# VectorE instead of ScalarE copies the raw queries out of PSUM in a gated delta-rule layer

### What is the reference?

```python
h = rmsnorm(x, norm_in_w)
proj = h @ w_in
qkv, z_g, b_g, a_g, gate_b, gate_c, h_c, z_c = jnp.split(proj, split_at, axis=-1)
qkv = jax.nn.silu(causal_depthwise_conv(qkv, conv_qkv_w))
q, k, v = jnp.split(qkv, 3, axis=-1)
q = l2norm(q.reshape(shp)) * (GDN_HEAD_DIM ** -0.5)
k = l2norm(k.reshape(shp))
beta = jax.nn.sigmoid(b_g)
g = -jnp.exp(A_log) * jax.nn.softplus(a_g + dt_bias)
o = gated_delta_rule_chunked(q, k, v, g, beta)
o = rmsnorm(o, gdn_norm_w) * jax.nn.silu(z_g.reshape(shp))
y_c = gate_b * (causal_depthwise_conv(gate_c * h_c, conv_w) + conv_b) * jax.nn.silu(z_c)
x = x + jnp.concatenate([o, y_c], axis=-1) @ w_out
```

### What was edited?

The copy of the raw queries is taken out of ScalarE's order, where it stood behind the copy of the raw keys, and put into VectorE's, behind the two spreads of the unit two before (nominal times 6.2 and 6.9 in a unit of 20) and ahead of the first state update (7.2) and the scaled values (7.4). Its waits are the same: the bank is full, and the tail of the block before is in place.

```diff
@@ scalar: project(n)
                 yield T * n + PROJ["k"] + 3.3
                 shifted("k")
-                yield T * n + PROJ["q"] + 3.3
-                shifted("q")
                 yield T * n + CONV["k"] + 2.3
                 wait_full(act, ("Ck", n))
@@ vector: gram(n)
                 hd, r = divmod(n, 4)
                 h = slice(4 * r, 4 * r + 4)
+                yield T * n + PROJ["q"] + 3.8
+                wait_full(dve, ("Pq", n))
+                if n:
+                    dve.wait_ge(tail_ok, 3 * n + 2)
+                taken(("Pq", n), dve.tensor_copy(out=xp["q"][:, 3:515], in_=bank(("Pq", n))[:, :]))
                 yield T * n + TURN_K + 0.9
                 key = ("KT", n)
```

### What did one profiled run look like?

How to read it: one execution, slowest core, us unless ns; L and a number is a source line. 1 busy time by engine, 2 the same in 40 slices (tenths; PEclk the granted TensorE clock), 3 DMA queues, 4 the chain that set the end, 5 groups by cost and what they waited for, 6 DMA issues and landing times.

```text
span 1106.1 us, 22764 instructions; the slowest of 8 cores (1096.4 to 1106.1 us)
## 1 busy us (share of the span) xinstructions
PE 973.9 (88%) x5445; PEld 630.9 (57%) x5445; DVE 561.2 (51%) x1414; ACT 584.7 (53%) x1122; POOL 584.1 (53%) x1437
## 2 busy tenths in 40 slices
PE   1376899899999999999998999879499999999997
PEld 0243677676766767767776676764144444444443
DVE  2533465655656556566565665534134444533333
ACT  4645567777677776777767768532022222222222
POOL 1205777777777877777876877604144444330000
PEclk9998899999999999999999999659699999999999
DMA  9602222222222222222222222008802222104443
GB/s 207 181 23 46 55 45 50 48 49 57 45 50 48 51 56 47 48 47 51 55 48 44 50 51 46 21 2 167 137 14 42 35 43 36 25 1 139 152 153 109
DMA packets 86493, 71.21 MB, mean 64 GB/s; under 512 B 39232, under 2 KB 72800, under 8 KB 86368
## 3 DMA queue, kind: packets, MB, share of 16 engines
q1 hardware_dynamic: 65808, 48.75, 16.2%
q0 software_dynamic: 20560, 21.01, 13.3%
HBM read 71.80 MB, written 18.94 MB: 82 GB/s over the span
## 4 chain that ended last, share of the span: by engine, by line
PE 61%; issue 10%; DVE 9%; DMA 8%; ACT 6%; POOL 3%; SPq 2%; DVEq 0%; ACTq 0%; POOLq 0%
PE p_pb L733 18%; PE p_pb L748 10%; PE p_pb L646 9%; PE p_pb L580 8%; PE p_pb L593 5%; DMA s_wbuf<-wsg 3%; PE p_pb L606 3%; DVE s_td L1055 3%; DVE s_Xf L1011 2%; PE p_pb L618 2%; ACT s_kq L822 1%; DMA scr_x<-s_Xf 1%; SPq L356 1%; DMA s_Xb<-scr_x 1%; PE p_pb L701 1%
## 5 line engine op out<-in xcount | busy, mean ns | idle before, releaser
L733 PE MATMUL p_pb<-s_hT,s_wbuf 128*128 128x512 bf16 x1024 | 225.9, 384 | 16.0 <-DMA s_wbuf<-wsg 16.0
L580 PE MATMUL p_pb<-s_hT,s_wbuf 128*128 128x512 bf16 x768 | 225.1, 391 | 0.6 <-DVE s_AQ L1034 0.6
L481 POOL TENSOR_TENSOR s_tw<-s_Xb,s_UVb 32x15 f32<-32x15 f32 (+7 forms) x480 | 144.5, 301 | 81.9 <-DMA s_Xb<-scr_x 28.2
L484 POOL TENSOR_TENSOR s_UVb<-s_UVb,s_tw 32x15 f32<-32x15 f32 (+7 forms) x480 | 149.5, 311 | 70.0 <-POOL s_tw L481 1.7
L733 PEld LDWEIGHTS p_pb<-s_hT,s_wbuf 128*128 128x128 bf16 x1024 | 101.1, 99 | 140.7 <-issue 22.9
L525 POOL TENSOR_TENSOR s_acc<-s_Bsb,s_acc 128x512 f32<-128x512 f32 x32 | 40.5, 1264 | 132.0 <-DVE s_xp L1131 132.0
L580 PEld LDWEIGHTS p_pb<-s_hT,s_wbuf 128*128 128x128 bf16 x768 | 63.0, 99 | 48.3 <-issue 9.7
L1120 DVE TENSOR_TENSOR s_xp<-p_pb,s_Csb 128x512 f32<-128x512 f32 x32 | 22.1, 692 | 125.6 <-PE p_pb L733 88.7
L1067 DVE TENSOR_TENSOR s_UV<-s_UVc,s_diagm 128x512 fp32r<-128x512 f32 x64 | 43.5, 720 | 66.4 <-DMA s_UVc<-scr_uv 65.9
L1082 DVE TENSOR_TENSOR s_W<-s_W,p_pb 128x512 fp32r<-128x512 f32 x64 | 43.9, 686 | 52.8 <-PE p_pb L646 52.2
L606 PE MATMUL p_pb<-s_hT,s_wbuf 128*128 128x512 bf16 x256 | 70.4, 384 | 0.0
(11 more groups left out here) (160 smaller groups left out, 2269.4 us busy)
## 6 DMA issues: line engine op xcount, KB each, us to landing
s_wbuf<-wsg POOLq DMA_DIRECT2D x64, 256.0 KB, 4.8
s_xt<-x SPq DMA_DIRECT2D x16, 512.0 KB, 8.9
s_Grow<-scr_g SPq DMA_DIRECT2D x32, 256.0 KB, 3.4
scr_x<-s_Xf SPq DMA_DIRECT2D x32, 256.0 KB, 2.3
s_xr<-x SPq DMA_DIRECT2D x16, 512.0 KB, 4.8
y<-s_yt SPq DMA_DIRECT2D x16, 512.0 KB, 3.7
s_wo<-wout POOLq DMA_DIRECT2D x4, 1024.0 KB, 26.1
scr_uv<-s_UVb SPq DMA_DIRECT2D x32, 64.0 KB, 1.7
```

Source lines behind the costliest of these rows:

```text
L481: own.up(pool.tensor_tensor(out=tw[:, 0:i, i:16], in0=x[:, 0:i, i:i + 1].to_broadcast([32, i, 16 - i]), in1=u[:, i:i + 1, i:16].to_broadca ...
L484: own.up(pool.tensor_tensor(out=u[:, 0:i, i:16], in0=u[:, 0:i, i:16], in1=tw[:, 0:i, i:16], op=ALU.subtract))
L580: i = pe.matmul(bank(key)[:, :], lhsT=w[:, c, col[s]:col[s] + 128], rhs=hT[:, c, blk(tb)], start=(c == 0), stop=(c == 7))
L733: i = pe.matmul(bank(key)[:, :], lhsT=wbuf[n % 2][:, ch, col:col + 128], rhs=hT[:, ch, blk(tb)], start=(ch == 0), stop=(ch == 7))
```

### How fast was the old version?

| what | value |
| --- | --- |
| median of 3 runs | 1114.22 us (1111.05 to 1115.5) |
| profiled execution | 1107.84 us, span of its slowest core 1106.1 us |
| busy share of the span: PE, DVE, ACT, POOL | 88%, 51%, 53%, 53% |
| from 130 to 690 us (560 us): PE, DVE, ACT, POOL busy | 520.69, 339.41, 406.14, 419.53 us |
| granted TensorE clock in that stretch | 1.00 |

### Did it help?

New time over old: 1.0061, so slower.

The changed kernel takes 1120.95 us (median) where the kernel before takes 1114.22: a ratio of 1.0061, 95% interval 1.004 to 1.0081. It is slower by 0.6%. The forecast was 1113 us. One of the five runs of the changed kernel took 1206.03 us with one die at a lower granted clock (0.81); the ratios here compare the fast runs alone, and are not the quotients of the medians.

A forecast was written before the change was run, and what follows sets the result against it. It took a unit of about 20 us to be held by TensorE, waiting for ScalarE, and by a GpSimd and DMA ring. A 9 us gain, eaten almost whole, left 1114.2 less about 1: 1113 us, between 1101 and 1129.

The forecast's parts named there:

- its sum: Delta-rule stage: at best 0.5 us a unit over 31 units, 15 us; about 0.3 us, 9 us, left; then nearly all eaten.
- the convolution would start 0.4 us late: Query convolution: copy ends near 409.93 us against a start at 409.51, inside the 0.65 us TensorE wastes a little later.
- ScalarE's relief: Before the SiLU TensorE waits for: 0.57 us off ScalarE, at best 0.5 us a unit, near 0.3 us left, 9 us.
- the ring over GpSimd and the DMA queue: Solved block's copy, next block's load, GpSimd's steps: not shortened, its later load eats the gain almost whole, leaving about 1 us.
- The strongest way to the other side: Head boundaries: load late by 1 or 2 us, copy stalls TensorE, 0.6 us a unit, 1133 us; slower by over 0.5%: 0.30.

### Why was the prediction wrong?

The change moves the copy of the raw queries, 0.57 us in each of 32 units, from ScalarE to VectorE, behind the spread of the solved blocks. It came out 0.6% slower, at 1120.95 us against 1114.22, where 1113 us were forecast.

The main cause is the copy's place in VectorE's order, not the engine that does it. VectorE works through its instructions in a fixed order, and the copy stands behind two that wait for transfers from DRAM: in the first unit the decay matrix, in the later ones the spread, which lays the solved blocks out to full blocks. The query convolution needs the copy, and TensorE stands still with it. With the copy moved ahead of the spread in every unit the kernel took 1102.62 us, and with the first unit's copy left to ScalarE besides, 1097.04 us, where the kernel before took 1110.62 beside them (ratios 0.9939, and 0.9893 with an interval of 0.986 to 0.9927).

Two stretches of the span are told apart here: the fill, from the first matmul of the key convolution to the first write of the mixed values, and the steady part, from there to the last such write. The change made the fill 5.9 us longer and the steady part 2.3 us longer, as means over the eight cores. The step of the prediction that failed is its sum: it read one unit in the middle, took 31 units to be like it, and put the fill and TensorE's clock at nothing.

- **The fill was no term of the sum, and it is what tipped the balance.** The first copy stands behind the first decay matrix, whose rows land late: TensorE waited 4.7 to 5.7 us for it and then ran at half clock for 7 to 10 us, where the kernel before neither waits nor loses clock. The fill went from 78.3 to 84.2 us. With only the first four copies back on ScalarE it was 78.5 us, and the kernel took as long as before (ratio 1.0004, 0.9988 to 1.002). With all other copies ahead of the spread, the first unit's copy on VectorE instead of ScalarE made 81.1 us of 77.4.
- **The clock was no term either.** After waits for the copy TensorE's granted clock fell to half, in the unit shown for some 7 us, where the kernel before has full clock in the steady part until its drain. Two cores with equal waits (6.1 and 6.0 us) but 3.4 and 13.6 us at half clock took 590.9 and 594.4 us. Against the kernel with the copy ahead of the spread, waits and low clock together cost 12.3 us in the steady part (596.6 against 584.3): the 10 us that are gained there, and 2.3 more.
- **That the convolution would start 0.4 us late, inside a wait that was wasted anyway, held in most units only.** On the slowest core TensorE waited for the copy 7 times in 560 us, up to 2.0 us, because the solved blocks sometimes land later than in the unit I had read. One unit of the timeline stood for all.
- **That ScalarE's relief is worth about 0.3 us a unit, 9 us, is near what was measured.** With the copy ahead of the spread in every unit the steady part fell from 594.3 to 584.3 us. TensorE's wait for ScalarE ahead of the key transposes went from 18.1 to 19.8 us, by core, to 7.6 to 8.1, about as much. In part this is luck: the forecast came to 0.3 us, down from 0.5, with a copy that starts the convolution late, which that kernel does not have.
- **That the ring over GpSimd and the DMA queue would eat this gain came true in the sum, but not by the ring.** The forecast held that GpSimd's solving, with the store and the load of the blocks, limits a unit beside TensorE, so that the load lands later against a TensorE that runs ahead. With only the fill's loss undone the steady part was 594.4 us, so the gain was eaten. But the ring is not what holds it: with the copy out of the load's way the steady part shrank by 10 us, and by 11 with the first unit's copy on ScalarE. The load at the ring's end cost time only where the copy was queued behind it.
- **The strongest way to the other side named the right mechanism** (a late load holds the copy, and the copy holds TensorE) and the place, the head boundaries: 54.3 of the 57.6 us that TensorE waited for the copy in the steady part, over the eight cores, lie in the first two units of a head. It priced this as an even 0.6 us a unit. It came as a few waits, most of the longer ones followed by a stretch at half clock, and a fixed sum in the fill. That GpSimd's work on the taps makes those loads late, as it held, was not tested.

Not separated by a run: how much of the loss in the steady part is the waits themselves and how much the clock behind them, since 19 of the 21 falls of the clock came within 2 us of a wait for the copy (the other two followed a wait of about 2 us for GpSimd). The cores with equal waits suggest some 0.34 us per microsecond at half clock ((594.4 - 590.9) / (13.6 - 3.4)). A line through all eight cores, steady part less wait against time at half clock, gives 0.38, and without any time at half clock 583.4 us, near the 583.2 and 584.3 us of the two kernels that have the copy ahead of the spread. By this estimate the waits cost 7.2 us and the clock 6.0 on average, which leaves little for a third cause.

### What carries over to other kernels?

Before moving work to a less busy engine, read what stands ahead of it in that engine's order and what that waits for: an instruction that waits for a DMA passes its wait on to all that is behind it, and an idle share of 50% says nothing of it. Look at the worst unit and at the first units of a pipeline, not at one typical unit. Where the moved work is ready early, put it ahead of the wait: here that one slot was worth 1.2 points (ratio 1.0061 behind the spread, 0.9939 ahead of it).

### What was not expected of the hardware?

A wait of TensorE of 1.39 us was enough to be followed by about 7 us at a granted clock of 0.50, though it had been busy for 18.82 of the 20 us from 380 to 400 us at a clock of 1.00; other waits of the changed kernel were not followed by a fall (core 1 waited 6.1 us in all in the steady part and lost the full clock for only 3.4 us). The length of the wait alone does not tell: on core 5 a wait of 0.72 us before 331.2 us was followed by a fall at 331.7, on core 7 one of 1.25 us before 257.0 us by none, and in the kernel before one of 1.85 us before 605.0 us by none.
